# Per unit, the products with the rounded weights of all 16 chunks ahead of those with the low part

## The chip, the core and the metric

The kernel runs on one core of a Trainium2 chip. The metric is the device time of one execution in microseconds. TensorE is called PE below, VectorE DVE, ScalarE ACT, GpSimd POOL and SyncE SP.

## What is computed

A decoder trunk of two layers, for 256 prompt tokens and 8 x 4 sample tokens together (T = 288), with D_MODEL = 2048 and D_FF = 8192. Cut to what matters here:

```python
def _layer(x, pos, st, lp):
    h = _rmsnorm(x, lp['norm_mix_pre'])
    y, new_st = _token_mixers(h, pos, st, lp)   # h @ w_in, 16 heads, y @ w_out
    x = x + _rmsnorm(y, lp['norm_mix_post'])
    h = _rmsnorm(x, lp['norm_mlp_pre'])
    u = jnp.square(jax.nn.relu(jnp.einsum('btd,df->btf', h, lp['w_up'])))
    x = x + _rmsnorm(jnp.einsum('btf,fd->btd', u, lp['w_down']), lp['norm_mlp_post'])
    return x, new_st
```

The token mixers are 8 gated-delta heads ("gdn"), 4 retention heads ("ret") and 4 mLSTM heads ("mls"). All inputs and outputs are float32.

## The kernel before

**Units.** All large products are cut into units: 128 output columns of a weight matrix times all 288 tokens, over 16 chunks of 128 of the inner dimension. A unit is the sum in one PSUM tile, `PU[s % 2]`. Four units (s = 0 to 3) are a quad, and a layer has 52 quads: "first" (columns of the first head), 8 "gdn", 4 "ret", 3 "mls" (each makes the next head's columns while its own head is computed), 4 "out", then four rounds of 4 "up" and 4 "down" (the first "up" quad is "up_first", the first round's "down" are "down0", the last round's "down_last"). That makes 416 units in two layers.

**Split operands.** Weights and activations are split into a rounded part and the rest. SP loads the raw weights in groups of four chunks (`RAW`), ACT rounds a group into `WH` (line 732, semaphore hi_ready), DVE subtracts for the low part `WL` (line 1018, lo_ready). Both are double-buffered by unit, and a group of the next but one unit may be written once unit_done tells that the unit is over. The activations are `HH`/`HL` (the normalised X, made by ACT and, in line 1023, by DVE, semaphore hl_ready) or `UH`/`UL` (heads' or MLP's results, ul_ready). Each chunk k gives three products: WH x high, WH x low, WL x high; the three stand together, chunk by chunk, so a unit is 48 products.

**Order.** Every engine runs a program written out by hand in slots. A quad has 32 slots (t), a unit 8 (kk = t % 8). `unit_part` issues on the PE the 6 products of two chunks per slot; behind them in the slot come, where there are any, norm sums (`norm_part`), steps of the head (`mixer`) and of the next head's convolution (`gdn_front`). At kk = 0 the PE waits for psum_read (DVE has read the unit before last), at every fourth chunk for lo_ready, and in unit 0 of some quads at each chunk for hl_ready or ul_ready. ACT and DVE have the same slots: they convert one group for the next unit in every second slot, and DVE reads PU (`evac`) at the last.

**Norms.** In "first" and "up_first" the normalisation runs beside unit 0: ACT makes HH of chunk c, three chunks later the square of chunk c (tile AE, a ring of four), and the PE sums the squares over partitions in PCD (`norm_sum`), two per slot behind the six products. The square of chunk c waits for the sum of chunk c - 4. From the 16 sums ACT makes S, and only then goes on to the quad's own slots, WH of unit 1 from its second group on among them. Ahead of "up_first" DVE updates X (`update_x`, lines 1032 and 1035), two chunks at a time, and makes HL between the updates. In "first" DVE makes all 16 HL first, then its gate steps. In "out" and "down_last" a sum or two stand in the fourth slot of a unit.

Of the kernel before, what the change touches and what calls it, by code (L numbers as in the profile page):

```python
# [33 lines left out]
T = SEQ + NS  # L34
TILES = ((0, 128, 128), (128, 256, 128), (256, 288, 32))
NC_ = D_MODEL // HD
# [93 lines left out]
def build(nc, d):  # L130

    with ExitStack() as ctx:
        def sb(name, shape, dt=F32):
            return ctx.enter_context(nc.sbuf_tensor(name, shape, dt))
# [3 lines left out]
        def sem(name):  # L138
            if name not in sems:
                sems[name] = ctx.enter_context(nc.semaphore(name))  # L140
            return sems[name]
# [7 lines left out]
        WH = [sb(f"WH{i}", [128, NC_, HD], F32R) for i in range(2)]  # L149
        WL = [sb(f"WL{i}", [128, NC_, HD], F32R) for i in range(2)]  # L150
# [68 lines left out]
        PU = [ctx.enter_context(nc.psum_tensor(f"PU{i}", [128, 512], F32)) for i in range(2)]  # L219
# [61 lines left out]
        def ul_before(l, kind, q):  # L281

            return l * (NC_ * (1 + MLP_Q)) + (0 if kind == "out" else NC_ * (q + 1))
# [159 lines left out]
        def _(pe):  # L443
            def mm(out, lhsT, rhs, start=True, stop=True):
                return nc.tensor.matmul(out, lhsT, rhs, start=start, stop=stop, skip_group_check=True)  # L445

            def unit_part(Q, t, kind, l, x):

                s, kk = divmod(t, 8)
                hi, lo = (UH, UL) if kind in ("out", "down", "down0", "down_last") else (HH, HL)  # L450
                if kk == 0:

                    pe.wait_ge(sem("psum_read"), 4 * Q + s + 1)
                if kk % 2 == 0:

                    pe.wait_ge(sem("lo_ready"), 16 * Q + 4 * s + kk // 2 + 1)
                for k in (2 * kk, 2 * kk + 1):
                    if s == 0:

                        if kind == "first":  # L460
                            pe.wait_ge(sem("hl_ready"), 2 * l * NC_ + k + 1)
                        elif kind in ("out", "down", "down0", "down_last"):
                            pe.wait_ge(sem("ul_ready"), ul_before(l, kind, x[0]) + k + 1)
                        elif kind == "up_first":
                            pe.wait_ge(sem("hl_ready"), (2 * l + 1) * NC_ + k + 1)
                    mm(PU[s % 2][:, 0:T], WH[s % 2][:, k], hi[:, k], k == 0, False)
                    mm(PU[s % 2][:, 0:T], WH[s % 2][:, k], lo[:, k], False, False)
                    last = mm(PU[s % 2][:, 0:T], WL[s % 2][:, k], hi[:, k], False, k == NC_ - 1)
                if kk == 7:
                    last.then_inc(sem("unit_done"), 1)  # L470

# [237 lines left out]
            def quad(Q, kind, l, x, front=None, last_head=None):  # L709
                for t in range(SLOTS):  # L710
                    unit_part(Q, t, kind, l, x)
                    norm_part(t, kind, l, x)
                    mixer(t, kind, l, x)
                    if last_head:
                        mixer(t, "mls", l, last_head, last=True)
                    if front:
                        gdn_front(t, front)
# [872 lines left out]
```

## Time and profile before

| | us |
|---|---|
| three runs | 3504.68, 3505.45, 3510.32 |
| median | 3505.45 |
| span of the profiled execution | 3502.5 |
| PE busy in it | 3349.0 (96%) |
| DVE busy | 2055.0 (59%) |
| ACT busy | 1369.1 (39%) |

The span is that of one execution, from its first instruction to its last; the page gives no other time of it. It is 2.95 us below the median of the runs. Busy time of the PE is a union of overlapping matmuls, so work there is better read from the distance of one start to the next.

### The profile page before, as it was taken

The page shows a single profiled execution, that of the slowest core. Times are in us where ns is not written, and L with a number is a line of the kernel's source. Part 1 is how long each engine was busy: PE and PEld are TensorE (multiplying, and loading weights), DVE is VectorE, ACT ScalarE, POOL GpSimd, SP SyncE. Part 2 cuts the span into 40 slices and gives each one's busy share as a digit, 9 for nine tenths or more (in the row PEclk, how much of TensorE's full clock was granted, in tenths as well). Part 3 has the DMA queues.
Part 4 walks back from the last instruction along what each step waited for, and adds up shares of the span by engine and source line. Part 5 has one row for each costly group of instructions (what it writes and reads, how often), then busy time and mean ns, then how long its engine had stood idle before and what let it go on. Part 6 is the DMA issues. An engine that isn't in the chain of part 4 may idle for free.

```text
span 3502.5 us, 73180 instructions
## 1 busy us (share of the span) xinstructions
PE 3349.0 (96%) x23896; PEld 3192.9 (91%) x23896; DVE 2055.0 (59%) x4125; ACT 1369.1 (39%) x2956; POOL 213.1 (6%) x225
## 2 busy tenths in 40 slices
PE   5999999999899999999969999999998999999997
PEld 5888888999899999999958888889898999999997
DVE  5777766654654545555467777666546545454554
ACT  4444433333443333333344444333334333343333
POOL 1111111110000000000011110111100000000000
PEclk9999999999999999999989999999999999999999
DMA  3333334444345544544423333444443445545444
GB/s 131 115 117 109 108 125 157 156 131 150 121 164 164 167 163 161 168 160 164 145 83 108 111 113 109 135 159 147 129 160 124 166 163 165 163 163 168 159 165 139
DMA packets 265795, 499.36 MB, mean 143 GB/s; under 512 B 34112, under 2 KB 39264, under 8 KB 265376
## 3 DMA queue, kind: packets, MB, share of 16 engines
q1 hardware_dynamic: 243072, 443.46, 38.7%
q0 software_dynamic: 14496, 51.05, 4.3%
q10 hardware_dynamic: 8064, 2.80, 0.3%
q8 instruction: 86, 1.41, 0.2%
q14 instruction: 77, 0.63, 0.1%
HBM read 475.20 MB, written 22.01 MB: 142 GB/s over the span
## 4 chain that ended last, share of the span: by engine, by line
PE 83%; DVE 7%; issue 4%; ACT 2%; DMA 2%; DVEq 0%; SPq 0%; ACTq 0%; POOLq 0%; POOL 0%
PE PU L445 69%; PE PCD L445 6%; PE PE_ L445 3%; PE PAB L445 3%; PE PF L445 2%; DMA RAW<-in_w 1%; DVE WL L1018 1%; ACT WH L732 1%; DVE Y L1032 1%; ACT AE L732 1%; DVE Y L1284 1%; DVE X L1035 0%; DVE Y L1384 0%; DVE Z L1398 0%; DMA out_sout<-Y 0%
## 5 line engine op out<-in xcount | busy, mean ns | idle before, releaser
L445 PE MATMUL PU<-HH,WH 128*128 128x288 f32 x4096 | 1287.8, 314 | 56.1 <-DVE HL L1023 47.4
L1018 DVE TENSOR_TENSOR WL<-RAW,WH 128x512 fp32r<-128x512 f32 x1668 | 1108.0, 708 | 237.7 <-ACT WH L732 226.0
L732 ACT ACTIVATE WH<-RAW 128x512 fp32r<-128x512 f32 x1669 | 957.9, 620 | 683.9 <-PE PU L445 464.3
L445 PE MATMUL PU<-HL,WH 128*128 128x288 f32 x4096 | 1219.3, 298 | 0.0
L445 PE MATMUL PU<-HH,WL 128*128 128x288 f32 x4096 | 1214.5, 297 | 0.0
L445 PEld LDWEIGHTS PU<-HH,WH 128*128 128x128 f32 x4096 | 780.5, 191 | 101.2 <-DVE HL L1023 48.8
L445 PEld LDWEIGHTS PU<-HL,WH 128*128 128x128 f32 x4096 | 781.7, 191 | 7.9
L445 PEld LDWEIGHTS PU<-HH,WL 128*128 128x128 f32 x4096 | 781.6, 191 | 0.0
L445 PE MATMUL PU<-UH,WH 128*128 128x288 f32 x2560 | 773.1, 302 | 6.3 <-DVE WL L1018 5.5
L445 PE MATMUL PU<-UL,WH 128*128 128x288 f32 x2560 | 757.6, 296 | 0.0
L445 PE MATMUL PU<-UH,WL 128*128 128x288 f32 x2560 | 754.9, 295 | 0.0
L445 PEld LDWEIGHTS PU<-UH,WH 128*128 128x128 f32 x2560 | 482.2, 188 | 11.9 <-DVE WL L1018 6.0
L445 PEld LDWEIGHTS PU<-UL,WH 128*128 128x128 f32 x2560 | 483.1, 189 | 2.9
L445 PEld LDWEIGHTS PU<-UH,WL 128*128 128x128 f32 x2560 | 484.2, 189 | 0.0
L732 ACT ACTIVATE AE<-AE 128x288 f32<-128x288 f32 (+2 forms) x320 | 143.1, 450 | 622.6 <-DVE AE L1406 470.9
L1423 DVE TENSOR_TENSOR Y<-Y,PU 128x288 f32 (+1 forms) x96 | 43.7, 455 | 276.3 <-PE PU L445 276.3
L1406 DVE SCALAR_TENSOR_TENSOR AE<-PU,S 128x288 f32<-128x288 f32 x128 | 58.6, 458 | 235.7 <-PE PU L445 235.7
L732 ACT ACTIVATE AE<-Y 128x288 f32 (+1 forms) x64 | 28.5, 446 | 279.7 <-DVE Y L1415 141.2
L381 POOL TENSOR_TENSOR Y<-Y,c_own 32x1024 f32<-32x1024 f32 x32 | 64.8, 2026 | 677.7 <-ACT Y L732 529.3
L445 PE MATMUL PCD<-AE,ONES 128*128 128x288 f32 x256 | 84.6, 430 | 9.3 <-ACT AE L732 9.1
L445 PE MATMUL PAB<-Y 32*128 32x512 f32 (+1 forms) x224 | 84.9, 483 | 7.3 <-DVE Y L1328 7.2
L1436 DVE TENSOR_SCALAR UH<-AE 128x288 f32 (+1 forms) x128 | 39.7, 310 | 80.1 <-ACT AE L732 80.1
(251 smaller groups left out, 2539.5 us busy)
## 6 DMA issues: line engine op xcount, KB each, us to landing
RAW<-in_w SPq DMA_DIRECT2D x1669, 256.0 KB, 3.7
SIN<-in_sin POOLq DMA_DIRECT2D x32, 512.0 KB, 3.9
out_sout<-Y POOLq DMA_DIRECT2D x32, 512.0 KB, 3.8
BC<-gate_rows POOLq DMA_DIRECT2D x32, 304.0 KB, 4.3
AUX<-in_aux POOLq DMA_DIRECT2D x32, 152.0 KB, 3.8
X<-in_x SPq DMA_DIRECT2D x4, 576.0 KB, 7.5
out_y<-X SPq DMA_DIRECT2D x4, 576.0 KB, 2.8
Y<-in_gw POOLq DMA_DIRECT2D x2, 1024.0 KB, 5.1
```

The source lines that it names most:

```text
L381: pool.tensor_tensor(VEXP[0:NS], U_[0:NS, 2].unsqueeze(1).to_broadcast([NS, NB, HD]), OWN[0:NS].unsqueeze(2).to_broadcast([NS, NB, HD]), A ...
L445: return nc.tensor.matmul(out, lhsT, rhs, start=start, stop=stop, skip_group_check=True)
L732: return nc.scalar.activation(out, in_, f, **kw)
L1018: tt(WL[s % 2][:, k], RAW[c][:], WH[s % 2][:, k].bitcast(F32), ALU.subtract).then_inc(sem("lo_ready"), 1)
L1032: stt(Y[:, c], Y[:, c], gain[:, c:c + 1], RS[:], ALU.mult, ALU.mult).then_inc(sem("y_scaled"), 1)
L1284: ts(DX[:, a:b], bc[:, a:b], CUR[:, j, 0:1], 0.0, ALU.subtract, ALU.max).then_inc(sem("gdn_dx"), 1)
L1406: stt(UPE[s % 2], psum, 0.0, S[:], ALU.max, ALU.mult).then_inc(sem("up_relu"), 1)
L1423: tt(yc, yc, psum, ALU.add).then_inc(sem("y_added"), 1)
L1436: ts(uh, UPT[s % 2], 1.0, None, ALU.mult).then_inc(sem("uh_ready"), 1)
```

## The change

It concerns the PE's program alone. In a unit, the 32 products with WH (high and low activations of all 16 chunks) now come first, three chunks in each of slots 0 to 4 and the last chunk in slot 5, and then the 16 products with WL, four in slot 5 and six each in slots 6 and 7. So each slot still has six. WH is waited for by hi_ready, at every fourth chunk; lo_ready is waited for at every fourth product with WL. Unit 0 of an "out" quad keeps the old order. The values are the same up to the order of the sum.

```diff
--- before.py
+++ after.py
@@ -444,6 +444,22 @@
             def mm(out, lhsT, rhs, start=True, stop=True):
                 return nc.tensor.matmul(out, lhsT, rhs, start=start, stop=stop, skip_group_check=True)
 
+            def high_part(Q, s, k, kind, l, x, psum, hi, lo):
+
+                if k % 4 == 0:
+
+                    pe.wait_ge(sem("hi_ready"), 16 * Q + 4 * s + k // 4 + 1)
+                if s == 0:
+
+                    if kind == "first":
+                        pe.wait_ge(sem("hl_ready"), 2 * l * NC_ + k + 1)
+                    elif kind in ("out", "down", "down0", "down_last"):
+                        pe.wait_ge(sem("ul_ready"), ul_before(l, kind, x[0]) + k + 1)
+                    elif kind == "up_first":
+                        pe.wait_ge(sem("hl_ready"), (2 * l + 1) * NC_ + k + 1)
+                mm(psum, WH[s % 2][:, k], hi[:, k], k == 0, False)
+                mm(psum, WH[s % 2][:, k], lo[:, k], False, False)
+
             def unit_part(Q, t, kind, l, x):
 
                 s, kk = divmod(t, 8)
@@ -451,21 +467,31 @@
                 if kk == 0:
 
                     pe.wait_ge(sem("psum_read"), 4 * Q + s + 1)
-                if kk % 2 == 0:
-
-                    pe.wait_ge(sem("lo_ready"), 16 * Q + 4 * s + kk // 2 + 1)
-                for k in (2 * kk, 2 * kk + 1):
-                    if s == 0:
-
-                        if kind == "first":
-                            pe.wait_ge(sem("hl_ready"), 2 * l * NC_ + k + 1)
-                        elif kind in ("out", "down", "down0", "down_last"):
-                            pe.wait_ge(sem("ul_ready"), ul_before(l, kind, x[0]) + k + 1)
-                        elif kind == "up_first":
-                            pe.wait_ge(sem("hl_ready"), (2 * l + 1) * NC_ + k + 1)
-                    mm(PU[s % 2][:, 0:T], WH[s % 2][:, k], hi[:, k], k == 0, False)
-                    mm(PU[s % 2][:, 0:T], WH[s % 2][:, k], lo[:, k], False, False)
-                    last = mm(PU[s % 2][:, 0:T], WL[s % 2][:, k], hi[:, k], False, k == NC_ - 1)
+                psum = PU[s % 2][:, 0:T]
+                if kind == "out" and s == 0:
+
+                    for k in (2 * kk, 2 * kk + 1):
+                        high_part(Q, s, k, kind, l, x, psum, hi, lo)
+                        if k % 4 == 0:
+                            pe.wait_ge(sem("lo_ready"), 16 * Q + 4 * s + k // 4 + 1)
+                        last = mm(psum, WL[s % 2][:, k], hi[:, k], False, k == NC_ - 1)
+                    if kk == 7:
+                        last.then_inc(sem("unit_done"), 1)
+                    return
+                if kk < 5:
+                    for k in range(3 * kk, min(3 * kk + 3, NC_)):
+                        high_part(Q, s, k, kind, l, x, psum, hi, lo)
+                if kk == 5:
+                    high_part(Q, s, NC_ - 1, kind, l, x, psum, hi, lo)
+                    low = range(0, 4)
+                if kk > 5:
+                    low = range(6 * kk - 32, 6 * kk - 26)
+                if kk >= 5:
+                    for k in low:
+                        if k % 4 == 0:
+
+                            pe.wait_ge(sem("lo_ready"), 16 * Q + 4 * s + k // 4 + 1)
+                        last = mm(psum, WL[s % 2][:, k], hi[:, k], False, k == NC_ - 1)
                 if kk == 7:
                     last.then_inc(sem("unit_done"), 1)
```

**What moves on the PE.** In the names, PU0 and PU1 are the two PSUM tiles of units, WH0/WH1 and WL0/WL1 the weight buffers, PCD<-AE,ONES a norm sum. Unit 0 of "up_first", slot 6, before (chunks 12 and 13):

```order
L465 REGISTER_ALU [waits lo_ready]
L445 MATMUL PU0<-HH,WH0 128x288 [waits hl_ready]
L445 MATMUL PU0<-HL,WH0 128x288
L445 MATMUL PU0<-HH,WL0 128x288
L465 REGISTER_ALU
L445 MATMUL PU0<-HH,WH0 128x288 [waits hl_ready]
L445 MATMUL PU0<-HL,WH0 128x288
L445 MATMUL PU0<-HH,WL0 128x288
L474 REGISTER_ALU
L445 MATMUL PCD<-AE,ONES 128x288 [waits squares]
L474 REGISTER_ALU
L445 MATMUL PCD<-AE,ONES 128x288 [waits squares]
```

After, the end of slot 4 (chunk 14) with its two sums, and the begin of slot 5 (chunk 15, then the first products with WL):

```order
L459 REGISTER_ALU
L445 MATMUL PU0<-HH,WH0 128x288 [waits hl_ready]
L445 MATMUL PU0<-HL,WH0 128x288
L500 REGISTER_ALU
L445 MATMUL PCD<-AE,ONES 128x288 [waits squares]
L500 REGISTER_ALU
L445 MATMUL PCD<-AE,ONES 128x288 [waits squares]
L459 REGISTER_ALU
L445 MATMUL PU0<-HH,WH0 128x288 [waits hl_ready]
L445 MATMUL PU0<-HL,WH0 128x288
L445 MATMUL PU0<-HH,WL0 128x288 [waits lo_ready]
L445 MATMUL PU0<-HH,WL0 128x288 x3
```

Before, a sum pair stands behind two chunks' HL. Now the first five pairs stand behind three chunks' HL each; the last three stand behind WL products alone.

Unit 1 of "up_first", from chunk 2's second product to chunk 4, before:

```order
L445 MATMUL PU1<-HL,WH1 128x288
L445 MATMUL PU1<-HH,WL1 128x288
L445 MATMUL PU1<-HH,WH1 128x288
L445 MATMUL PU1<-HL,WH1 128x288
L445 MATMUL PU1<-HH,WL1 128x288
L456 REGISTER_ALU
L445 MATMUL PU1<-HH,WH1 128x288 [waits lo_ready]
L445 MATMUL PU1<-HL,WH1 128x288
```

After, the same unit around chunk 4, which now waits for hi_ready as product 8:

```order
L445 MATMUL PU1<-HH,WH1 128x288
L445 MATMUL PU1<-HL,WH1 128x288
L451 REGISTER_ALU
L445 MATMUL PU1<-HH,WH1 128x288 [waits hi_ready]
L445 MATMUL PU1<-HL,WH1 128x288
L445 MATMUL PU1<-HH,WH1 128x288
L445 MATMUL PU1<-HL,WH1 128x288
```

and around its first product with WL, which is product 32:

```order
L445 MATMUL PU1<-HL,WH1 128x288
L445 MATMUL PU1<-HH,WH1 128x288
L445 MATMUL PU1<-HL,WH1 128x288
L445 MATMUL PU1<-HH,WL1 128x288 [waits lo_ready]
L445 MATMUL PU1<-HH,WL1 128x288 x3
L445 MATMUL PU1<-HH,WL1 128x288 [waits lo_ready]
L445 MATMUL PU1<-HH,WL1 128x288 x3
```

The wait for lo_ready stood at product 12 and is now at product 36 for the same group, and a wait for hi_ready stands at product 8. On DVE, ACT, SP and POOL the instructions and their order are the same.

## Rows read from the trace of the kernel before

**Rows 1.** The page, part 4: the chain, by engine and by line.
```profile
PE 83%; DVE 7%; issue 4%; ACT 2%; DMA 2%; DVEq 0%; SPq 0%; ACTq 0%; POOLq 0%; POOL 0%
PE PU L445 69%; PE PCD L445 6%; PE PE_ L445 3%; PE PAB L445 3%; PE PF L445 2%; DMA RAW<-in_w 1%; DVE WL L1018 1%; ACT WH L732 1%; DVE Y L1032 1%; ACT AE L732 1%; DVE Y L1284 1%; DVE X L1035 0%; DVE Y L1384 0%; DVE Z L1398 0%; DMA out_sout<-
```

**Rows 2.** Stretches: length, then busy of PE, PEld, DVE, ACT, POOL; PEclk, DMA, GB/s.
```profile
943.20:1716.40 773.20, 773.20 (x5784) 772.04 (x5783) 397.95 (x722) 293.07 (x552) 0.00 (x0) 1.00 0.50 164
```

**Rows 3.** Timeline of the PE, MLP stage: start, length, operation, [idle before <-releaser].
```profile
1018.26 0.29 PE L445 MATMUL PU<-HH,WL 128*128 128x288 f32 x1
1018.40 0.30 PE L445 MATMUL PU<-HH,WH 128*128 128x288 f32 x1
...
1020.00 0.30 PE L445 MATMUL PU<-UH,WH 128*128 128x288 f32 x1
```

**Rows 4.** Waits of the PE: us in total, times, longest.
```profile
PE PU L445 <- DVE HL L1023: 47.4, 4, 19.5
...
PE PU L445 <- DVE WL L1018: 12.4, 7, 2.8
...
PE PU L445 <- DVE COLB L1139: 1.8, 1, 1.8
```

**Rows 5.** Timeline of DVE, ahead of the first "down" quad's last chunk.
```profile
1021.72 0.46 DVE L1438 TENSOR_TENSOR UL<-AE,UH 128x288 f32 x1
```

**Rows 6.** Timeline of the PE, "up_first" of layer 0.
```profile
903.39 0.61 PE L445 MATMUL PU<-HH,WH 128*128 128x288 f32 x1 [4.92 <-DVE HL L1023]
...
919.29 0.51 PE L445 MATMUL PU<-HH,WH 128*128 128x288 f32 x1
...
920.29 1.13 PE L445 MATMUL PCD<-AE,ONES 128*128 128x288 f32 x4
...
922.80 0.51 PE L445 MATMUL PU<-HH,WH 128*128 128x288 f32 x1
...
925.50 0.40 PE L445 MATMUL PU<-HH,WH 128*128 128x288 f32 x1 [0.73 <-DVE WL L1018]
```

**Rows 7.** Timeline of DVE, the same stage (x2 and x4 are merged instructions).
```profile
902.82 0.94 DVE L1023 SCALAR_TENSOR_TENSOR HL<-X,NG,HH 128x288 fp32r<-128x288 f32 x2
...
917.87 1.96 DVE L1023 SCALAR_TENSOR_TENSOR HL<-X,NG,HH 128x288 fp32r<-128x288 f32 x4
```

**Rows 8.** Timeline of ACT, the same stage.
```profile
923.22 0.50 ACT L732 ACTIVATE S<-PCD,EPSC 128x288 f32<-128x288 f32 x1 [2.59 <-PE PCD L445]
...
924.10 1.66 ACT L732 ACTIVATE WH<-RAW 128x512 fp32r<-128x512 f32 x3
```

**Rows 9.** Timeline of the PE, unit 0 of "first" of layer 1.
```profile
1764.22 0.61 PE L445 MATMUL PU<-HH,WH 128*128 128x288 f32 x1 [18.09 <-DVE HL L1023]
...
1767.33 0.85 PE L445 MATMUL PU<-HH,WH 128*128 128x288 f32 x1
...
1773.34 0.51 PE L445 MATMUL PU<-HH,WH 128*128 128x288 f32 x1
...
1774.35 1.13 PE L445 MATMUL PCD<-AE,ONES 128*128 128x288 f32 x4
```

**Rows 10.** Timeline of DVE, the same stage: HL of chunk 14.
```profile
1774.17 0.52 DVE L1023 SCALAR_TENSOR_TENSOR HL<-X,NG,HH 128x288 fp32r<-128x288 f32 x1 [0.49 <-ACT HH L732]
```

**Rows 11.** Timeline of the PE, start of unit 2 of the first "out" quad.
```profile
796.67 0.61 PE L445 MATMUL PU<-UH,WH 128*128 128x288 f32 x1 [2.77 <-DVE WL L1018]
```

**Rows 12.** Timeline of ACT, the same place.
```profile
795.27 2.17 ACT L732 ACTIVATE WH<-RAW 128x512 fp32r<-128x512 f32 x4
```

**Rows 13.** Timeline of the PE, unit 3 of "first" of layer 1.
```profile
1816.59 1.33 PE L445 MATMUL PE_<-AE,ONES 128*128 128x288 f32 x2 [11.91 <-ACT AE L732]
```

**Rows 14.** Stretches of "up_first": columns as in rows 2.
```profile
905.30:908.60 3.30, 3.09 (x9) 1.97 (x9) 3.27 (x8) 2.27 (x6) 0.00 (x0) 0.50 0.01 2
908.80:912.10 3.30, 3.16 (x17) 2.39 (x16) 3.27 (x7) 2.42 (x7) 0.00 (x0) 1.00 0.00 0
...
915.50:918.90 3.40, 2.44 (x12) 1.46 (x10) 3.37 (x8) 2.52 (x7) 0.00 (x0) 1.00 0.00 0
```

## Prediction, made before the changed kernel was run

> **What bounds the kernel now.** I read the page's chain and busy shares first, then the clock and the spacing of matmuls in the MLP stage, then the waits of the PE, then the timelines at the few places where the PE stands still on one of the operands that the change reorders. The chain is 83% PE, 69% of the span in the products into PU [rows 1]. In the long MLP stretch the PE is busy 773.20 of 773.20 us at full clock [rows 2]. There a product starts 0.13 us after the one before, and 48 of them fill a unit of 6.40 us. It is 0.13 us (1018.26 to 1018.40) also where the PE passes a wait for lo_ready at chunk 12, and the 12 products from there to the next unit, quad and loop body take 1.60 us, 12 x 0.133 [rows 3]. So there a wait that is already met costs nothing, and the three kinds of product cost the same: most of the kernel is a fixed number of products (19968, before and after) at a fixed spacing.
>
> What is left for the change is where the PE does wait for PU's operands: 12.4 us for WL and 47.4 us for HL [rows 4]. The seven waits for WL are three places, each in both layers (the start of unit 3 of "first", the start of unit 2 of the first "out" quad, and chunk 4 of unit 1 of "up_first"), and one at 83.9 behind the gates, which in layer 1 is put down to COLB, so it is not WL's. In the "down" quads UL of chunk 15 ends at 1022.18 [rows 5], before product 45 at 1020.00 + 45 x 0.133 = 1026.0, and also before product 30 at 1024.0, where the new order needs it.
>
> **The change part by part.** A unit keeps 48 products in eight slots of six, so mixers and norm sums stand at the same number of products as before. What moves is when an operand is first needed. A group of four chunks of WH is needed at product 0, 8, 16, 24, not 0, 12, 24, 36. WL is needed from product 32 on. HL of chunk k is needed at product 2k, not 3k, and behind chunk 15's HL there are 17 products of the unit still to do, not 2. DVE, ACT, SP and POOL keep their order.
>
> *Added waits.* Four more per unit, 4 x 416 = 1664; by [rows 3] each is free. The bound: 0 to a few ns each (rival E).
>
> *Term 1, unit 0 of "up_first", twice.* The PE shares this unit with the norm sums, two per slot. HL is paced by DVE, which makes two chunks, scales two of Y and updates X in 2.51 us; its last four start at 917.87 and follow each other by 0.43 us, so HL of chunk 14 ends at 919.24 (917.87 + 2 x 0.43 + 0.51) and that of chunk 15 near 919.8 [rows 7]. Before, the PE is then starting slot 6 (919.29) and starts unit 1 at 922.80: a full-clock slot with sums is 1.76 us ((922.80 - 919.29) / 2) [rows 6]. After, slot 4 ends with chunk 14. It can start at 919.24 plus the 0.06 us with which the PE follows HL (902.82 + 0.51 = 903.33 to 903.39 [rows 6, 7]): 919.30. Its two products, then two sums, bring slot 5 to 919.30 + 0.26 + 0.75 = 920.31 (0.75 is the rest of a slot behind its six products: 1.76 less 920.29 - 919.29). Slots 5, 6 and 7 are 3 x 1.76, so unit 1 starts at 925.6, 2.8 us later. Sums 14 and 15 move with it, and so does S, which ACT makes from them, and behind S in ACT's queue the WH of unit 1's groups 1 to 3 [rows 8]: group 1 ended at 924.72 (924.10 + 0.62), now at 927.52. The PE wants it at product 8, at 925.60 + 1.3 = 926.9, and waits until 927.6. Before, it went on at 925.50, behind WL [rows 6], with 36 products left (4.9 us, until 930.4); now 40 are left, 5.4 us: 933.0. Unit 2 thus starts **2.6 us** later. WH's next groups follow by 0.5 us each, under the 1.07 us that the PE takes per group; WL's come from 927.6 on and are needed from 930.8. From there the PE is the bound until the end of the layer, so nothing catches up. Layer 1 has the same pattern. Sum: +5.2 us. Bounds: +2.5 to +2.8 each at full clock.
>
> *Term 2, unit 0 of "first", twice.* Here the PE and ACT hold each other: HH of chunk j waits (over the ring of four squares) for the sum of chunk j-8. HL of chunk 14 ends at 1774.69 (1774.17 + 0.52 [rows 10]). The PE reaches slot 4 at 1773.34 as before, runs chunks 12 and 13, and would want chunk 14 at 1774.1; it gets it at 1774.75, and the sums of the slot start at 1775.01, where they started at 1774.35 [rows 9]: **+0.66 us**. Chunk 15's HL comes some 0.8 us behind it, while the sums run. Units 1 and 2 follow at the PE's pace, and the gate chain on DVE hangs on the projection at the end of unit 1, so the 0.66 us stays. Layer 0 has the same step. Sum: +1.3 us; bounds 0 to +0.9 each.
>
> *Term 3, the WL wait of unit 2 of the first "out" quad, twice.* The PE starts at 796.67, behind WL [rows 11]. The WH of that group ended at 795.88 (four of 0.61 from 795.27, so 795.27 + 0.61); DVE needs 0.69 us and two hand-overs for WL. With hi_ready alone the PE starts at 795.95, **0.72 us** earlier; not the whole 2.77 us, as ACT's WH itself came late, behind a square that waited for DVE and that for the output DMA [rows 12]. Groups 1 to 3 follow by 0.52 us, the PE needs one per 1.07 us. Sum: -1.4 us; bounds -0.5 to -0.75 each.
>
> *Term 4, the WL wait of unit 3 of "first", twice.* It goes, as ACT is far ahead with WH there. But six products later the PE waits 11.91 us for ACT at slot 24's column sum [rows 13], whose time is set by DVE's gate chain. The 2 us lengthen that wait. **0 us**, bound -0.2.
>
> *Term 5, the WL wait at chunk 4 of unit 1 of "up_first".* It is part of term 1.
>
> Sum: 5.2 + 1.3 - 1.4 = +5.1 us. The page is of one execution with a span of 3502.5 us; the median of the three runs is 2.95 us above it. The change is added to the median: 3505.45 + 5.1 = **3510.5 us**, or 0.15% later.
>
> **The rivals.** *B, the clock.* After the idle stretch before "up_first" the PE runs at the half level (1.2 GHz) until about 908.7, then at 2.4 GHz with 3.16 us busy in 3.30, and 2.44 of 3.40 in a later stretch [rows 14]. The new order does less there: by 919.3 it has run 28 products and 8 sums, where before it was 36 and 12. The clock may then fall again or stay low. Up to chunk 14 that costs nothing, as HL is late anyway. If it is still low behind chunk 14, a slot costs 3.11 us in place of 1.76 (1764.22 to 1767.33 [rows 9]), 1.35 us more, for one or two slots at one or both places: +1.4 to +5.4 us, 3512 to 3516, typically 3514. It passes the 0.2% mark from 2 us on. For it: the thinner work. Against: at half clock the same work fills twice the time, and in [rows 14] the clock came back under such work.
>
> The Trainium skill says (Perfetto Trace Analysis, Matmul Optimizations) that "The matmul engine dynamically scales power based on utilization, so it's important that matmuls execute back-to-back in batches". By this rule B would be the likelier case and the sum 3514; the trace agrees in so far as the level fell after the idle stretch, and speaks against it in so far as 2.44 us busy of 3.40 kept the full level.
>
> *C, the tail is hidden.* If something else held unit 1 and S as long, terms 1 and 2 would be about nothing: 3504 to 3506. Against it: ACT starts S at 923.22 [rows 8] after an idle stretch that PE's last sum ends, so nothing else holds it.
>
> *D, faster.* The WL waits come back whole: 12.4 us [rows 4] less the 1.8 us of the seventh, so -10.6 us, 3494.8. It needs that WH be early at all six places and that the tail of 17 products cost nothing. Against it: the WH times of terms 1 and 3.
>
> *E, slower by the waits.* Every added wait, or a run of WL products in a row, costs the PE a little. From 7 us / 1664 = 4.2 ns each the kernel is slower by over 0.2%; at 10 ns it is +17 us, 3527. Place: every unit, also of the MLP. Against it: the even 0.13 us of [rows 3], across waits and across changes of weights and of the moving operand.
>
> **How the numbers follow.** Forecast 0.50, B 0.24, C 0.12, D 0.08, E 0.06. The three runs spread from 3504.68 to 3510.32, so I give the forecast +-3 us. About 0.2% (7.0 us: below 3498.4 or above 3512.5) is what a measurement of this kernel can tell from no change. Slower: 0.06 of the forecast's upper end, 0.18 of B, 0.06 of E: 0.30. Faster: 0.06 of D. Same: 0.64. The range from 3504 to 3517 holds the forecast, B and most of C, and leaves out D, E and the ends of the spread.
>
> **What would show it.** In the changed kernel's profile: the same 6.40 us per MLP unit (else E); the PE's waits for WL in PU almost gone; in "up_first" the PE idle before chunks 8, 10, 12 and 14 with releaser HL, unit 1 starting 22.2 us after unit 0 (19.4 before) and a wait for WH in unit 1; the wait before PE_ in "first" longer by about 2 us (term 4); the start of unit 1 of "first" later by 0.66 us; unit 2 of "out" 0.7 us behind WH. Wrong would be a granted clock of 0.5 behind HL's chunk 14 (B), or HL arriving at another time because ACT's squares wait for the moved sums, which I hold to be early enough (HL of chunk 15 needs the sum of chunk 7, which ends about 1 us ahead).

## The result, and the profile after

| | before | after |
|---|---|---|
| median of the runs of the first comparison | 3510.32 (9 runs) | 3516.50 (9 runs, 3507.04 to 3521.52) |
| ratio | | 1.0021, 95% interval 1.0011 to 1.0031 |
| the same, measured again later | 3508.16 (35 runs) | 3517.61 (11 runs, 3511.74 to 3519.46) |
| ratio | | 1.0021, 1.0012 to 1.0030 |
| span of the profiled execution | 3502.5 | 3515.8 |

The changed kernel is slower by about 7.4 us (0.0021 x 3510), with 4 to 11 us in the interval. The forecast of +5.1 us had the direction, but it called "no measurable difference" the likeliest, and that is not what came out.

The busy times of the page and its chain, as in [rows 1]:

```profile
PE 3362.2 (96%) x23896; PEld 3207.3 (91%) x23896; DVE 2053.1 (58%) x4125; ACT 1371.9 (39%) x2956; POOL 215.1 (6%) x225
...
PE 83%; DVE 8%; issue 4%; ACT 2%; DMA 2%; DVEq 0%; SPq 0%; ACTq 0%; POOLq 0%; POOL 0%
PE PU L445 68%; PE PCD L445 6%; PE PE_ L445 3%; PE PAB L445 3%; PE PF L445 2%; DMA RAW<-in_w 2%; DVE WL L1044 1%; DVE Y L1058 1%; ACT WH L758 1%; DVE Y L1310 1%; ACT AE L758 1%; DVE X L1061 0%; DVE HL L1049 0%; DVE Y L1410 0%; DVE Z L1424 0
```

The bound is the same. Stretches of the kernel after (length; busy and count of PE, PEld, DVE, ACT, POOL; PEclk; DMA; GB/s): the MLP stage, to be held against [rows 2], and two parts of "up_first" of layer 0:

```profile
946.10:1719.30 773.20, 773.20 (x5784) 772.03 (x5783) 397.27 (x721) 293.11 (x552) 0.00 (x0) 1.00 0.50 163
900.00:909.00 9.00, 6.07 (x18) 5.01 (x19) 8.86 (x19) 5.35 (x14) 0.00 (x0) 0.50 0.00 1
909.20:919.00 9.80, 7.05 (x34) 5.11 (x32) 9.42 (x20) 6.32 (x16) 0.00 (x0) 1.00 0.01 2
```

The MLP stage holds the same 5784 products in the same 773.20 us. A timeline of the PE in it, against [rows 3]:

```profile
1018.95 2.30 PE L445 MATMUL PU<-HH,WL 128*128 128x288 f32 x16
1021.08 0.29 PE L445 MATMUL PU<-UH,WH 128*128 128x288 f32 x1
```

Sixteen WL products in a row, with their four waits, take 2.13 us, 16 x 0.133.

Waits of the PE, against [rows 4] (us in total, times, longest):

```profile
PE PU L445 <- DVE HL L1049: 56.0, 14, 19.3
PE PE_ L445 <- ACT AE L758: 28.0, 2, 14.0
...
PE PU L445 <- ACT WH L758: 5.2, 4, 2.3
```

WL is gone from this list; HL has grown from 47.4 us at 4 places to 56.0 at 14. The PE in "up_first" of layer 0, against [rows 6]:

```profile
901.75 0.61 PE L445 MATMUL PU<-HH,WH 128*128 128x288 f32 x1 [4.92 <-DVE HL L1049]
...
911.78 0.40 PE L445 MATMUL PU<-HH,WH 128*128 128x288 f32 x1 [1.43 <-DVE HL L1049]
...
914.29 0.40 PE L445 MATMUL PU<-HH,WH 128*128 128x288 f32 x1 [0.74 <-DVE HL L1049]
...
917.66 0.40 PE L445 MATMUL PU<-HH,WH 128*128 128x288 f32 x1
...
918.78 0.51 PE L445 MATMUL PU<-HH,WH 128*128 128x288 f32 x1
...
924.08 0.51 PE L445 MATMUL PU<-HH,WH 128*128 128x288 f32 x1
...
926.04 0.40 PE L445 MATMUL PU<-HH,WH 128*128 128x288 f32 x1 [0.52 <-ACT WH L758]
```

and ACT there, against [rows 8]:

```profile
924.49 0.50 ACT L758 ACTIVATE S<-PCD,EPSC 128x288 f32<-128x288 f32 x1 [3.08 <-PE PCD L445]
...
925.38 1.66 ACT L758 ACTIVATE WH<-RAW 128x512 fp32r<-128x512 f32 x3
```

Chunk 14 starts at 917.66, slots 5, 6 and 7 take from 918.78 to 924.08 (3 x 1.77), and unit 1 starts 22.33 us after unit 0, 19.41 before. Its product 8 then waits for ACT's WH, which stands behind S (925.38 + 0.62 = 926.00).

The PE in unit 0 of "first" of layer 1, against [rows 9], and its column sum in unit 3, against [rows 13]:

```profile
1775.52 0.40 PE L445 MATMUL PU<-HH,WH 128*128 128x288 f32 x1 [0.47 <-DVE HL L1049]
1775.89 1.13 PE L445 MATMUL PCD<-AE,ONES 128*128 128x288 f32 x4
...
1818.09 1.33 PE L445 MATMUL PE_<-AE,ONES 128*128 128x288 f32 x2 [14.01 <-ACT AE L758]
```

The start of unit 2 of the first "out" quad, against [rows 11] on the PE and [rows 12] on ACT:

```profile
795.65 2.17 ACT L758 ACTIVATE WH<-RAW 128x512 fp32r<-128x512 f32 x4
...
796.32 0.49 PE L445 MATMUL PU<-UH,WH 128*128 128x288 f32 x1 [2.29 <-ACT WH L758]
```

The PE now starts 0.67 us behind the start of that WH, where it was 1.40 (796.67 - 795.27).

**What two traces can't tell.** The spans differ by 13.3 us, more than the times do. The rest lies in the head quads (gdn, ret, mls), where nothing waits on the reordered operands. Their sum over both layers is 1362.3 us in the trace of before and 1369.8 in that of after. But it differs as much between traces whose code in these quads is the same: 1362.3, 1367.1 and 1365.0 with the code of before, and 1361.2 to 1375.1 in six traces with the new order. So traces give the steps, and the sizes come from the times.

### The profile page after: what moved, and what is told of

Read it like the earlier page. It is cut to its first block, busy times and chain, and to the rows that moved or that the text cites. A ratio compares the mean times of both kernels' runs of the same rounds, so it can differ in the third digit from the quotient of the medians.

```text
span 3515.8 us, 73180 instructions
## 1 busy us (share of the span) xinstructions
PE 3362.2 (96%) x23896; PEld 3207.3 (91%) x23896; DVE 2053.1 (58%) x4125; ACT 1371.9 (39%) x2956; POOL 215.1 (6%) x225
## 4 chain that ended last, share of the span: by engine, by line
PE 83%; DVE 8%; issue 4%; ACT 2%; DMA 2%; DVEq 0%; SPq 0%; ACTq 0%; POOLq 0%; POOL 0%
PE PU L445 68%; PE PCD L445 6%; PE PE_ L445 3%; PE PAB L445 3%; PE PF L445 2%; DMA RAW<-in_w 2%; DVE WL L1044 1%; DVE Y L1058 1%; ACT WH L758 1%; DVE Y L1310 1%; ACT AE L758 1%; DVE X L1061 0%; DVE HL L1049 0%; DVE Y L1410 0%; DVE Z L1424 0%
## 5 line engine op out<-in xcount | busy, mean ns | idle before, releaser
L445 PE MATMUL PU<-HH,WH 128*128 128x288 f32 x4096 | 1179.0, 314 | 60.5 <-DVE HL L1049 56.0
L445 PE MATMUL PU<-HL,WH 128*128 128x288 f32 x4096 | 1126.7, 299 | 0.0
L445 PE MATMUL PU<-UH,WH 128*128 128x288 f32 x2560 | 708.4, 304 | 4.9 <-ACT WH L758 4.1
L445 PE MATMUL PU<-UL,WH 128*128 128x288 f32 x2560 | 695.4, 296 | 0.0
L445 PE MATMUL PU<-HH,WL 128*128 128x288 f32 x4096 | 629.8, 302 | 0.0
L445 PEld LDWEIGHTS PU<-HH,WL 128*128 128x128 f32 x4096 | 572.8, 191 | 7.6 <-issue 3.2
L445 PE MATMUL PU<-UH,WL 128*128 128x288 f32 x2560 | 387.4, 296 | 0.0
L445 PEld LDWEIGHTS PU<-UH,WL 128*128 128x128 f32 x2560 | 356.9, 189 | 0.0
```

## The experiments

T is the theory of the prediction: only the edges of stages count, a loss in unit 0 of "up_first" and of "first" and a gain elsewhere. All ratios are to the kernel before, each measured beside it. 0.0010 is 3.5 us. The one-line diffs that touch `if kind == "out"` are against the changed kernel, and what they call the old order is the branch that it keeps for unit 0 of "out". That branch has the products in the order of before, but not the waits: the first product of a group of four chunks waits for hi_ready, and lo_ready is waited for only at the third product, the first with WL, where the kernel before waits for it at the first. So all kernels made from the changed one have this moved wait in every unit that a text calls old or unchanged. It is not free of effect. The PE's waits for WL in the kernel that is described as before with the new order in unit 0 of "first" (e10_first_only) are

```profile
PE PU L445 <- DVE WL L1044: 3.9, 6, 1.6
```

against 12.4 us in [rows 4], and unit 1 of "up_first", whose products stand there in the old order, waits no longer ahead of a group but inside it:

```profile
930.35 0.40 PE L445 MATMUL PU<-HH,WL 128*128 128x288 f32 x1 [0.20 <-DVE WL L1044]
```

That unit takes 7.32 us there, 7.60 before and 7.36 in the changed kernel.

**The kernel before, once more.**

> The kernel before, unchanged, timed against itself. Both theories: ratio 1.000, its interval holding 1. What it tells is the wander: how far single runs spread (before: 3504.68 to 3513.79), what the mean granted clock of each run is, and how much the quads of the heads (gdn, ret, mls) differ between two profiles of the same program. Theory T (the change costs only in unit 0 of first and up_first, the rest is wander of the clock in the head stages) expects the head stages of this second profile to differ from the first by some us, up to 8, with no change in the code; rival R (the new order itself makes the head stages slower) expects them within 1 us.

Measured: 3510.89 us, ratio 0.9998 (0.9989 to 1.0007), span 3509.6 against 3502.5 of the first trace. Medians hold to 0.1%, one trace is good to some 7 us.

**The changed kernel with the old order in unit 0 of "first" and "up_first".**

```diff
-                if kind == "out" and s == 0:
+                if kind in ("out", "first", "up_first") and s == 0:
```

> The changed kernel, but unit 0 of first and of up_first has the old order (chunk by chunk WH, WH, WL); all other units have the new one. T: no tail in these four units. Unit 0 of up_first 19.4 us as before, unit 1 about 7.4 us (waits for WH, 0.2 us less than the old wait for WL), unit 2 of the first out quad starts 0.7 us earlier: 2 x -0.9 = -1.9 us against before. R: the head stages keep their extra, +2 us or more against before. Rival B2 (half-level clock after the WL wait in unit 3 of first is gone, since the idle stretch there is 2 us longer): +0.6 us in a layer where it strikes.

Measured: 3502.85 us, ratio 0.9987 (0.9977 to 0.9997), -4.6 us; T's -1.9 lies in the interval. The new order and the moved wait together are a gain away from the two units, and rival R, by which it would be a loss, falls. What B2 describes is in the trace: units 2 and 3 of "first" take 34.70 us in both layers, 0.8 us more than before.

**The kernel before with the new order in those two units alone, and the moved wait elsewhere.**

```diff
-                if kind == "out" and s == 0:
+                if not (kind in ("first", "up_first") and s == 0):
```

> The kernel before, but unit 0 of first and of up_first has the new order; all other units have the old one. T: +0.7 us per unit 0 of first, +2.9 us per unit 0 of up_first, unit 1 of up_first 7.6 us with its wait for WL, nothing gained at the first out quad: 2 x 3.6 = +7.1 us against before, thus 2 us more than the full change is expected to cost. R: less than the full change, +5 us or below, as the ordinary units have the old order.

Measured: 3516.75 us, ratio 1.0025 (1.0016 to 1.0034), +8.8 us, with T's +7.1 in the interval. The whole loss lies in 4 of the 416 units. As the moved wait of all other units is in this kernel too, and gains, the loss in the four is rather larger than 8.8 us (see the fit below).

**The two units apart, again with the moved wait elsewhere.** "up_first" alone (twice), then "first" alone:

```diff
-                if kind == "out" and s == 0:
+                if not (kind == "up_first" and s == 0):
```

> The kernel before, with the new order in unit 0 of up_first alone. Theory T: units 0 and 1 of up_first together 2.65 us longer in each layer (22.33 + 7.35 against 19.41 + 7.60), +5.3 us, ratio about 1.0015. The run e3_unit0_new had the same edit and that of unit 0 of first: T gives the latter the rest, 8.8 - 5.3 = about 3.5 us or less (the traces so far show 1.1 us per layer, 2.3 in all, against 1.3 in the prediction). Rival V (the loss of e3_unit0_new lies mostly in first, whose later sums move the idle stretches of the clock): no more than +2.5 us here.

Measured: 3511.81 us, ratio 1.0008 (0.9998 to 1.0018).

> The kernel of e6_up_first_only again, for its size. Theory T: +5.3 us, ratio 1.0015, and units 0 and 1 of up_first at 22.3 and 7.3 us in both layers. Rival V: +2.8 us or less, ratio 1.0008, with some other stage of this trace shorter than before by a like amount.

Measured: 3513.37 us, ratio 1.0011 (1.0002 to 1.0021). Both traces have units 0 and 1 of "up_first" at 22.3 and 7.3 us, so T's 5.3 us are there; the ratios, 2.8 and 3.9 us, hold it in their intervals and don't tell it from V. A low ratio here needn't mean what V says, as the moved wait in the other units takes part of the loss back.

```diff
-                if kind == "out" and s == 0:
+                if not (kind == "first" and s == 0):
```

> The kernel before, with the new order in unit 0 of first alone. Theory T: units 0 and 1 of first together about 0.95 us longer in each layer (traces so far: 31.4 against 30.3 us in layer 0, 31.0 against 30.1 in layer 1), +1.9 us, ratio about 1.0005. Rival V (the loss of e3_unit0_new lay mostly in first: it measured 8.8 us, e6_up_first_only 2.8 us): +6 us, ratio 1.0017.

Measured: 3512.65 us, ratio 1.0009 (0.9999 to 1.0018), +3.2 us: between T and V, and inconclusive alone. The moved wait is in this figure too.

**The changed kernel again.**

> The changed kernel again, for its size and for a second trace. Theory T as the prediction had it: +5.1 us, ratio 1.0015; with the terms as the traces show them (up_first +5.3, unit 0 of first +2.3, first out quad -1.5 to -3) +5 to +6. Rival W (the change costs what the first measurement's middle says, since something in the head stages is slower as well): +7.4 us, ratio 1.0021, and the same head stages longer in this trace too (unit 0 and 1 of the last mls quad of layer 1 at 17.48 and 10.77 us).

Measured: 3517.61 us, ratio 1.0021 (1.0012 to 1.0030), so +7.4 us is its size (W). W's place is not shown by it: units 0 and 1 of the last mls quad of layer 1 are again 17.6 and 10.7 us in this trace, but in that of e2_unit0_old, whose code there is the one of the changed kernel, they are 14.8 and 8.9.

**More waits.** In the kernel before, for every chunk:

```diff
                     mm(PU[s % 2][:, 0:T], WH[s % 2][:, k], hi[:, k], k == 0, False)
+                    pe.wait_ge(sem("hi_ready"), 16 * Q + 4 * s + k // 4 + 1)
                     mm(PU[s % 2][:, 0:T], WH[s % 2][:, k], lo[:, k], False, False)
+                    pe.wait_ge(sem("lo_ready"), 16 * Q + 4 * s + k // 4 + 1)
                     last = mm(PU[s % 2][:, 0:T], WL[s % 2][:, k], hi[:, k], False, k == NC_ - 1)
```

> The kernel before with one more wait, for a value that is already reached, on the second and on the third product of every chunk (for hi_ready and for lo_ready): 32 per unit, 13312 in all, on instructions that exist already, where the change adds 1664. Theory T: such a wait is free, the unit of the MLP stage stays at 6.40 us and the time within 3 us of before. Rival E (each costs the PE a little): at 1 ns +13 us, at 4.2 ns, from which the change alone would be 0.2% slower, +56 us, and 6.43 to 6.53 us per MLP unit.

Measured: 3509.29 us, ratio 1.0001 (0.9991 to 1.0012). The MLP stage of its trace (columns as above):

```profile
945.00:1717.00 772.00, 772.00 (x5776) 770.84 (x5775) 396.55 (x719) 293.27 (x551) 0.00 (x0) 1.00 0.50 163
```

772.00 / 5776 is 0.1337 us per product, as 773.20 / 5784 in [rows 2]. The upper end, 4.2 us over 13312 waits, is 0.3 ns each. Rival E falls.

**Two moves on ACT, without and with the new order.** The edits on ACT are these: in the first "out" quad a WH group ahead of the squares of slot 7, and in "up_first" S at slot 5, behind unit 1's first WH groups.

```diff
+                    early = kind == "out" and isinstance(x[1], int) and t == 7
+                    if early:
+                        hi_part(Q, (t + 1) // 2 + 4)
                     if kind in ("out", "down_last") and c == 7:
                         output_squares(t, kind, l, x)
...
-                    if t % 2:
+                    if t % 2 and not early:
                         hi_part(Q, (t + 1) // 2 + 4)
+                    if kind == "up_first" and t == 5:
+                        norm_scale(4 * l + 2, S, "s_ready")
...
-                prenorm(l, 2, NG[:, 1])
+                prenorm(l, 2, NG[:, 1], scale=False)
```

Without the new order:

> The kernel before, with its old order of products everywhere, plus the two moves on ACT of the run e4_best (in the first out quad the WH group ahead of the squares of slot 7; in up_first the norm scale S made at slot 5, behind the first WH groups of unit 1). Theory T (only the waits at the edges of stages count, the order of products inside a unit costs nothing): unit 1 of up_first falls from 7.60 to about 6.7 us in both layers, unit 2 of the first out quad by about 1.15 us in both, together -4.1 us, ratio about 0.9988, so 1.3 us less gain than T gives e4_best. Rival S (the new order inside the long quads is itself what made e4_best and the run with the old unit 0 come out 3 to 5 us lower than T's sum): no more than -1 us here.

Measured: 3502.58 us, ratio 0.9984 (0.9975 to 0.9994), -5.6 us, with T's -4.1 in the interval. Unit 1 of "up_first" is 6.61 us in both layers. S, by which it would be no more than -1, falls.

With the order of e2_unit0_old (twice):

> As the kernel with the old order in unit 0 of first and up_first and the new one elsewhere, and two moves in ACT's program: in up_first S is made after the WH of unit 1's groups 1 to 3 and not ahead of them, and in the first out quad the WH of unit 2's group 0 is made ahead of the first square. T: unit 1 of up_first about 6.7 us (no wait for WH; 7.6 before), unit 2 of the first out quad starts right behind DVE's reading of PU, 1.8 us earlier than before: 2 x -2.7 = -5.4 us against before, 3504.9 if before is 3510.3. R: -5.4 plus what the head stages add, -3 or worse.

Measured: 3498.90 us, ratio 0.9971 (0.9958 to 0.9983), -10.2 us. T missed: its -5.4 lies outside the interval (-6.0 to -14.7).

> The kernel of e4_best again (new order, but the old one in unit 0 of first, up_first and out, and the two moves on ACT), for its size. The stages as the traces show them give T's sum anew: units 0 and 1 of up_first -2.0 us in two layers, units 0 to 2 of the first out quad -5.0, together -7 us, ratio 0.9980. The first measurement of it gave -10.2 us, ratio 0.9971.

Measured: 3498.68 us, ratio 0.9969 (0.9959 to 0.9980), -10.9 us; units 0 and 1 of "up_first" are 19.4 and 6.6 us. This version beats both kernels, and it is the sum of its parts as measured (-4.6 - 5.6 = -10.2). T's second sum from the stages, -7.0, is the edge of the interval; what gains the rest isn't shown. What ends the wait at unit 2 of the first "out" quad now, in this trace:

```profile
797.38 0.39 PE L445 MATMUL PU<-UH,WH 128*128 128x288 f32 x1 [1.15 <-DVEq L1457]
```

Line 1457 is DVE's release of the PSUM tile (psum_read); ACT's weights are no longer last.

With the changed kernel as it is:

> The changed kernel, unit 0 of first and up_first in the new order too, with the two moves on ACT. Theory T: unit 0 of up_first stays at 22.3 us, since its tail hangs on HL and not on ACT; the wait for WH in unit 1 goes, 7.36 to about 6.6 us (twice -0.75), and the first out quad is about 1 us shorter per layer: 3.4 us below the changed kernel, so +4 us against before, ratio 1.0011. Rival U (what costs in the changed kernel is ACT, late with S and WH, and no tail on the PE): most of the +7.4 us goes, ratio 0.9995 to 1.0003, and unit 0 of up_first is shorter than 22.3 us.

Measured: 3509.39 us, ratio 0.9998 (0.9988 to 1.0008), some 7 us under the changed kernel where T said 3.4, a difference that two ratios with 3.5 us to either side don't settle. The time is U's, but its reason is not there: unit 0 of "up_first" is still 22.33 us. The PE and ACT in that trace:

```profile
918.48 0.40 PE L445 MATMUL PU<-HH,WH 128*128 128x288 f32 x1 [0.58 <-DVE HL L1055]
```

```profile
923.00 1.66 ACT L758 ACTIVATE WH<-RAW 128x512 fp32r<-128x512 f32 x3
926.17 0.50 ACT L758 ACTIVATE S<-PCD,EPSC 128x288 f32<-128x288 f32 x1 [1.52 <-PE PCD L445]
```

WH now stands ahead of S, and HL paces the PE as before: the tail of unit 0 is PE's own work behind HL.

**All runs together.** The kernels are made of five edits, with the moved wait as one of its own: every kernel made from the changed one has it, those made from the kernel before don't. A least squares fit with one number per edit, over the 243 single times for which there is a granted clock, gives the second last column; the last is the same fit of the mean granted clock. "Traces" is such a fit of the stage's time in the 14 traces, both layers together; in "out" it is good to some 2 us. The +- are 95% intervals.

| edit | predicted | traces | fit of the times | fit of the clock |
|---|---|---|---|---|
| new order in unit 0 of "up_first" | +5.6 | +5.8 (unit 0) | +6.5 +- 1.7 | -0.0009 +- 0.0006 |
| new order in unit 0 of "first" | +1.3 | +2.4 (units 0 to 3) | +5.0 +- 1.6 | -0.0017 +- 0.0006 |
| wait for lo_ready moved to the first product with WL | with the next row | -0.8 ("out", units 0 to 2), -0.4 ("up_first", unit 1) | -2.7 +- 1.8 | +0.0005 +- 0.0006 |
| new order in the other units | -1.8 with the row above | -2.4 ("out", units 0 to 2), +0.2 ("up_first", unit 1) | -1.9 +- 1.7 | +0.0002 +- 0.0006 |
| the two moves on ACT | | -2.2 ("out", units 0 to 2), -1.7 ("up_first", unit 1) | -5.7 +- 1.5 | +0.0004 +- 0.0005 |

(The prediction's +5.2 for "up_first" is +5.6 for unit 0 and -0.4 for unit 1, which with the -1.4 of "out" makes -1.8.) The first four sum to +6.9 us, within 1.5. The third and the fourth together are -4.6 +- 1.7; how they share it is less sure.

Among runs of one and the same kernel 0.001 of the mean granted clock goes with 2.3 us (correlation -0.80). At that rate the clock's -0.0017 in the second row would go with 3.9 us of its 5.0. This is an estimate and not a cause shown: at the same rate the first row's -0.0009 would be 2.1 us, but in "up_first" the longer time at the half level (900.00 to 909.00 above) falls where the PE waits for HL, and the trace's 5.8 us are full-clock slots. In the traces part of the fall shows in unit 3 of "first". Stretches of that unit in layer 0 (PEclk is the third figure from the end), first in the best version, whose unit 0 of "first" is in the old order:

```profile
56.70:83.50 26.80, 10.95 (x64) 9.48 (x62) 22.09 (x65) 12.40 (x32) 3.67 (x7) 0.75 0.21 72
83.50:768.20 684.70, 665.66 (x4604) 606.41 (x4605) 466.00 (x1019) 270.06 (x662) 96.71 (x94) 0.97 0.40 128
```

and in the kernel with the new order in unit 0 of "first" alone:

```profile
57.90:85.50 27.60, 12.09 (x64) 10.63 (x63) 22.05 (x65) 12.40 (x32) 3.67 (x7) 0.69 0.21 70
85.50:774.30 688.80, 668.37 (x4605) 608.43 (x4606) 467.12 (x1018) 270.07 (x662) 97.11 (x94) 0.96 0.40 128
```

The unit is 27.6 us at a mean of 0.69, against 26.8 at 0.75; the second line of each is the head quads behind it, 0.96 against 0.97 and 4.1 us longer. Units 2 and 3 of "first" together are 34.4 to 34.7 us, in place of 33.9, in 7 of the 10 layer instances with the new order in unit 0 and in 3 of 18 without. Why the clock falls more often there isn't shown. The head quads of both layers sum to 1370.7 us in the mean of the seven traces with the new order in unit 0 of "first" or "up_first" or both, and to 1363.7 in the seven without. But e6_up_first_only and e11_up_first_again are long in layer 0 too (687.5 and 687.9 us, against 681.6 to 685.0 in those seven), ahead of the only unit that they have in the new order, so part of this difference is chance.

## Why the prediction was right or wrong

**MLP and added waits.** Right: 6.40 us per unit, a free wait, now to within 0.3 ns.

**Term 1, "up_first".** Right in mechanism, place and size, but for one detail: the PE was to idle ahead of chunk 14 too, and it follows chunk 13 there without an idle stretch. Slot 4 ends with chunk 14, three slots of 1.77 follow, unit 1 starts 22.33 us behind unit 0 (22.2 forecast) and takes 7.36 with a wait for WH (7.4 forecast): +2.7 us per layer (2.6). That S and WH slip behind the moved sums is right too, and e13_after_act_moves takes that wait away.

**Term 2, "first": the step that failed.** The wait for HL of chunk 14 (0.47 us) and the later sums are there, in both layers. But "the 0.66 us stays", in sum +1.3 us with bounds of 0 to 0.9 each, was mis-sized: it measured +5.0 +- 1.6. The traces give 1.7 us for units 0 and 1 and 0.7 for units 2 and 3. Where the rest arises stays open. It goes with a lower granted clock, in unit 3 of "first" and perhaps in the head quads, and the sum had priced the clock at nothing there.

**Term 3, "out".** The mechanism was right in its place: the PE starts 0.73 us nearer to WH (0.72 forecast). The size was low: -1.8 us forecast with unit 1 of "up_first", -4.6 +- 1.7 by the fit and about -3.2 in the stage. And it doesn't need the new order in full: a part of it, -2.7 +- 1.8 by the fit, comes with the moved wait alone, while the products stay in their old order.

**Term 4.** The wait ahead of PE_ took the 2 us: 11.91 became 14.01, and units 2 and 3 of the trace of before and of after sum to 33.89 and 33.88 us in layer 0. In layer 1 it is 33.91 and 34.54. The bound of -0.2 had no room for this longer half-level stretch.

**The level.** "3505.45 + 5.1" rested on three runs. Before's median over 35 runs is 3508.16, so the same +5.1 would have read 3513.3, and the 3516.5 lies near the upper end of the range for this reason as much as for the term.

**The verdict.** "Same" at 0.64 rested on a mark of 7.0 us, "what a measurement of this kernel can tell from no change". That was set too wide: the interval of the ratio is 0.0010 to either side, 3.5 us, so that even +5.1 us would have stood clear of no change. And with terms good to 1 or 2 us each, 5.1 against 7.0 was no safe distance either. That the sum came as near as it did is in part luck: the misses are +0.9 in unit 0 of "up_first", within its interval, +3.7 in "first" and -2.8 in the other units, and the last two nearly cancel.

**Rivals.** B in its own place falls: the level stays at 0.50 until 909 there, longer than in [rows 14], but it is full again before chunk 14 and the slots behind it are 1.77 us. A lower clock goes with the new order in "first", where it wasn't looked for; that the thinner work is its cause isn't shown. The rule of the Trainium skill (Perfetto Trace Analysis, Matmul Optimizations) that power scales with utilization, and so wants matmuls back to back, fits the fall of 0.0017 and not the stretch from 909.2 on, where 7.05 us busy of 9.80 kept the full level. C falls (e3_unit0_new: 1.0025). D falls: at unit 1 of "up_first" and at "out" the wait became one for WH.

## What to carry to other kernels

Reordering products inside a unit is worth nothing where the PE is full, and is decided in the few units where an operand arrives piece by piece. There count what the PE still has to do behind the last pieces. In "up_first" three whole slots of 1.77 us came to stand behind the one with chunk 14, where before chunk 14 stood in the last slot. The unit took 2.9 us more; that it wasn't the whole of the three slots is because the PE used to come to chunk 14 later than HL did. So keep such a unit in the order in which its operands come. Where a unit starts with its weights late, first put each wait on the product that reads the operand: this alone brought about 2.7 +- 1.8 us here, with the products where they were. And when a kernel is rebuilt with one edit taken back, compare its waits with those of the kernel before, not only its order. Look at both ends of a wait before you take it away: moving the weights' own work forward on ACT brought 5.7 us, no less than the order and the waits of the PE together (4.6).

## What the runs showed that was not expected

- 13312 more waits on values already reached cost -3.2 to +4.2 us in all, at most 0.3 ns each.
- The time lost in "first" is twice what its four units show, and it goes with the clock, by a way that isn't shown: the kernels with the new order in unit 0 of "first" ran at a mean granted clock of 0.9707 to 0.9720, the others at 0.9724 to 0.9742, and 0.001 goes with 2.3 us.
- The head quads of the same code differ between two traces by up to 13.9 us (1361.2 and 1375.1), and by 7.0 us between two traces of one kernel (1374.8 and 1367.8). A difference of two spans under that says nothing of an edit; units 0 of "up_first" with the same code repeat to 0.03 us (19.41 to 19.44, 22.32 to 22.34).
